# Turning the normed rows of x by transposing transfers instead of on TensorE and VectorE

**Profile.** How to read it: one execution, slowest core, us unless ns; L and a number is a source line. 1 busy time by engine, 2 the same in 40 slices (tenths; PEclk the granted TensorE clock), 3 DMA queues, 4 the chain that set the end, 5 groups by cost and what they waited for, 6 DMA issues and landing times.

```text
span 913.5 us, 13596 instructions; the slowest of 8 cores (908.5 to 913.5 us)
## 1 busy us (share of the span) xinstructions
PE 863.0 (94%) x4802; PEld 415.7 (46%) x4802; DVE 391.9 (43%) x744; ACT 354.2 (39%) x650; POOL 135.4 (15%) x162
## 2 busy tenths in 40 slices
PE   2389999999999999999999999999999999999996
PEld 1155456555444444444444444444444444444442
DVE  1256736666443545546544414433224422344112
ACT  3352346577632557853433321333113321233101
POOL 3242037887500000000010000000000000000000
PEclk9999999999999999999999999999999999999999
DMA  9899949960496256852699964201142012410021
GB/s 175 204 250 157 150 74 144 145 104 1 57 188 126 72 134 150 210 127 93 105 206 219 208 116 138 69 1 47 70 138 70 1 47 93 116 47 1 1 93 69
DMA packets 69922, 100.75 MB, mean 110 GB/s; under 512 B 19664, under 2 KB 51808, under 8 KB 69856
## 3 DMA queue, kind: packets, MB, share of 16 engines
q0 software_dynamic: 37520, 42.99, 32.6%
q1 hardware_dynamic: 32336, 56.90, 19.9%
HBM read 121.89 MB, written 16.79 MB: 152 GB/s over the span
## 4 chain that ended last, share of the span: by engine, by line
PE 87%; DMA 6%; POOL 2%; DVE 2%; issue 1%; ACT 1%; SPq 0%; DVEq 0%; POOLq 0%; ACTq 0%
PE ps L891 23%; PE ps L927 21%; PE ps L831 12%; PE ps L636 7%; PE ps L853 6%; PE ps L842 6%; PE ps L691 3%; DMA xf<-x 3%; PE ps L911 3%; DMA ada_s<-ada_w 3%; PE ps L669 1%; PE ps L625 1%; PE ps L619 1%; POOL rot L545 1%; DVE tmp L1288 0%
## 5 line engine op out<-in xcount | busy, mean ns | idle before, releaser
L927 PE MATMUL ps<-w,hidden 128*128 128x512 bf16 x896 | 194.0, 379 | 1.8 <-DVE tmp L1288 1.8
L891 PE MATMUL ps<-h2T,w 128*128 128x512 bf16 x768 | 166.2, 379 | 0.0
L927 PEld LDWEIGHTS ps<-w,hidden 128*128 128x128 bf16 x896 | 87.6, 98 | 107.7 <-issue 2.3
L1351 DVE TENSOR_TENSOR hidden<-relu 128x512 bf16<-128x512 f32 x128 | 87.7, 691 | 107.7 <-ACT relu L1092 107.7
L1092 ACT ACTIVATE relu<-ps 128x512 f32<-128x512 f32 x128 | 76.4, 597 | 137.0 <-PE ps L891 124.5
L891 PEld LDWEIGHTS ps<-h2T,w 128*128 128x128 bf16 x768 | 75.1, 98 | 90.6
L1034 ACT ACTIVATE junk<-ps 128x1024 bf16<-128x1024 f32 x32 | 32.8, 1024 | 194.5 <-PE ps L927 123.9
L1283 DVE RECIPROCAL stat<-stat 128x1 f32<-128x1 f32 x32 | 5.2, 164 | 187.6 <-ACT stat L1037 187.6
L1058 ACT ACTIVATE esc<-ps,cc 128x512 f32<-128x512 f32 x64 | 42.3, 686 | 55.1 <-PE ps L831 54.9
L831 PE MATMUL ps<-hT,gate_a 128*128 128x512 bf16 x256 | 61.8, 385 | 0.0
L831 PE MATMUL ps<-hT,gate_b 128*128 128x512 bf16 x256 | 60.5, 379 | 0.0
(11 more groups left out here) (159 smaller groups left out, 975.0 us busy)
## 6 DMA issues: line engine op xcount, KB each, us to landing
w<-w_ff POOLq DMA_DIRECT2D x16, 1024.0 KB, 14.6
xs<-x1d SPq DMA_DIRECT2D x24, 512.0 KB, 4.0
xf<-x SPq DMA_DIRECT2D x16, 512.0 KB, 9.5
xs<-x SPq DMA_DIRECT2D x16, 512.0 KB, 4.7
x1d<-xs SPq DMA_DIRECT2D x16, 512.0 KB, 3.1
out<-xs SPq DMA_DIRECT2D x16, 512.0 KB, 2.9
ada_s<-ada_w POOLq DMA_DIRECT2D x4, 1024.0 KB, 21.7
adaA<-ada_w POOLq DMA_DIRECT2D x4, 1024.0 KB, 9.7
```

The costliest lines, as they stand in the source:

```text
L891: ins = eng.matmul(ps[:, 4 + f % 2, :], lhsT=w1[s_][:, k, fo:fo + 128], rhs=h_t[:, k, :], start=k == 0, stop=k == 7)
L927: ins = eng.matmul(ps[:, yb + half, :], lhsT=hidden[f // 8][:, f % 8, tl * 128:(tl + 1) * 128], rhs=w2[s_][:, f % 4, half * 512:(half + 1) ...
L1351: eng.tensor_tensor(out=hidden[f // 8][:, f % 8, :], in0=relu_sc[min(b, 1)][f % 2][:], in1=relu_sc[min(b, 1)][f % 2][:], op=ALU.mult).then ...
```

**Starting point.**

| | us |
|---|---|
| median of 3 runs | 914.1 (914.07 to 916.7) |
| the profiled execution's own time | 914.99 |
| its span, on the slowest core | 913.5 |
| TensorE busy | 863.0 (94%) |
| VectorE busy | 391.9 (43%) |
| ScalarE busy | 354.2 (39%) |
| GpSimd busy | 135.4 (15%) |

**Reference program.**

```python
h = _rmsnorm(x, mix_pre_g[l]) * (1.0 + sc_m) + sh_m
proj = h @ w_in                      # cut into u_pool, q, k, v, g_ret, gate_logits
y = _mixer(h, ...)                   # pooling branch, retention branch, gates, w_out
x = x + gt_m * _rmsnorm(y, mix_post_g[l])
h = _rmsnorm(x, ffn_pre_g[l]) * (1.0 + sc_f) + sh_f
x = x + gt_f * _rmsnorm(jnp.square(jax.nn.relu(h @ w_ff1[l])) @ w_ff2[l], ffn_post_g[l])
```

**Change tried.** SP now turns each scaled tile by a transposing transfer from `xb` straight into `hT`. The transposes on TensorE, their PSUM banks' copies on VectorE, and the waits on both are gone. A buffer of `xb` is free when its turn has landed. On SP's queue the turns of tiles 0 to 3 stand ahead of the constants and the loads of tiles 4 to 7; from tile 4 on the load of tile t+4 stands behind the turn of tile t. `scaled` waits for the four turns of its block, and stands behind the reciprocal of its step of the u loop.

```diff
@@ sp_program
+            def x_turned(t):
+
+                q.wait_ge(sem["pool_xn"], t + 1)
+                eng.dma_start_transpose(out=hT[:, t // 4, :, (t % 4) * 128:(t % 4 + 1) * 128],
+                                        in_=xb[t % 3][:]).then_inc(sem[f"xt{t % 3}"], 16)
+
...
+            for t in range(4):
+                x_turned(t)
             q.wait_ge(sem["ada1"], 16)
             eng.dma_start(out=cb[:, 128:CB_N], in_=cb_d[:, 128:CB_N]).then_inc(sem["cb"], 16)
             eng.dma_start(out=cb2[:], in_=cb2_d).then_inc(sem["cb"], 16)
+            for t in range(4, 8):
+                x_load(t)
             for t in range(4, NT):
-                x_load(t)
+                x_turned(t)
+                if t + 4 < NT:
+                    x_load(t + 4)
@@ pool_program, normed
                 if t >= 3:
-                    q.wait_ge(sem["pe_hT"], t - 2)
+                    q.wait_ge(sem[f"xt{t % 3}"], 16 * (t // 3))
@@ pe_program
-            def x_back(t):
-                q.wait_ge(sem["pool_xn"], t + 1)
-                if t >= 2:
-                    q.wait_ge(sem["dve_hT"], t - 1)
-                transposes(psb(4 + t % 2), xb[t % 3], 8).then_inc(sem["pe_hT"], 1)
...
-            for t in range(4):
-                x_back(t)
...
-                for t_ in TAFTER.get(t, ()):
-                    x_back(t_)
@@ dve_program
-            def x_evac(t):
-                q.wait_ge(sem["pe_hT"], t + 1)
-                eng.tensor_copy(out=hT[:, t // 4, :, (t % 4) * 128:(t % 4 + 1) * 128],
-                                in_=psb(4 + t % 2).rearrange("p (c n) -> p c n", c=8)).then_inc(sem["dve_hT"], 1)
...
             def scaled(b):
 
-                q.wait_ge(sem["dve_hT"], 4 * b + 4)
+                for i in range(3):
+                    q.wait_ge(sem[f"xt{i}"], 16 * ((4 * b + 6 - i) // 3))
...
-                for t_ in TAFTER.get(t, ()):
-                    x_evac(t_)
-                    if t_ % 4 == 3:
-                        scaled(t_ // 4)
                 if t + 8 < NT:
                     x_rs(t + 8)
+                if t in (1, 5, 9):
+                    scaled(t // 4 + 1)
```

More of the change, by code:

```diff
@@ L89 @@
     "cc idb cb cf tabs poolw u g q k v ada0 ada1 ada2 ada3 adaA adaB xl0 xl1 xl2 xl3 scb eps "
-    "act_sq act_rt dve_rs pool_xn pe_hT dve_hT pe_ada dve_mod dve_am dve_u dve_h dve_tab act_sin dve_pw "
+    "act_sq act_rt dve_rs pool_xn pe_ada dve_mod dve_am dve_u dve_h dve_tab act_sin dve_pw "
     "pe_u act_u pe_pool dve_pl pe_g act_sg "
@@ L95 @@
     "dve_e dve_mg dve_yrs dve_ytmp dve_y dve_frs dve_xn dve_h2 dve_hid "
-    "h2t0 h2t1 wbp wbr ga0 ga1 gb0 gb1 wo0 wo1 scr0 scr1 coef0 coef1 stE xp0 xp1 xs0 xs1 xo0 xo1 "
+    "xt0 xt1 xt2 h2t0 h2t1 wbp wbr ga0 ga1 gb0 gb1 wo0 wo1 scr0 scr1 coef0 coef1 stE xp0 xp1 xs0 xs1 xo0 xo1 "
     "w1_0 w1_1 w1_2 w1_3 w1_4 w1_5 w1_6 w1_7 w2_0 w2_1 w2_2 w2_3 w2_4 w2_5 w2_6 w2_7"
@@ L244, in build @@
         XN0 = [xn[0], xn[1], xnE[0], xnE[1]]
-        TAFTER = {0: (4, 5), 1: (6, 7), 4: (8, 9), 5: (10, 11), 8: (12, 13), 9: (14, 15)}
         W2ORDER = (0, 2, 4, 1, 3, 6, 5, 7)
@@ L707, in scores @@
                 q.wait_ge(sem["act_qkT"], T + 1)
-                q.wait_ge(sem["dve_hT"], NT)
                 q.wait_ge(sem["dve_s"], T)
@@ L722, in crossed @@
                     q.wait_ge(sem["act_on"], T - 1)
-                else:
-                    q.wait_ge(sem["dve_hT"], NT)
                 if T > 0:
@@ L1144, in dve_program @@
                 x_rs(t)
[L1145 to L1148, removed]
             q.wait_ge(sem["cc"], 16)
```

**Forecast.** The prediction took the start, until about 67 us, as bound by the arrival of x through full DMA engines, not by TensorE. It summed 9 + 5 - 4 = 10 us, plus about 1 us for weights: 914 + 11 = 925 us, range 917 to 936.

**Effect.** The kernel now needs 4.4% more time.

| | before | after |
|---|---|---|
| median, us | 914.09 | 956.62 (950.68 to 965.41, 4 runs) |
| ratio of the times | | 1.0442, 95% interval 1.0419 to 1.0464 |
| span of the profiled execution, us | 913.5 | 949.1 |
| first silu matmul (line 691) in it, us | 88.70 | 124.05 |

The kernel is slower by 4.4%, about 40 us (0.0442 x 914). The profiled execution is the fastest of the four. Its span grew by 35.6 us, and the first silu matmul already comes 35.4 us later, so in this execution the loss lies ahead of it, in the u stage (rows loaded, normed, turned and projected to u), and nothing is won or lost behind.

What follows compares the result with a forecast made beforehand.

Steps and rivals of the forecast that it cites:

- The sign and the path of the loss: Slower, chance 0.85: transfers added to the bottleneck queue make rows and turns late, and the loss reaches the kernel's end.
- The sum: Start of the kernel, up to the first silu matmul: 9 + 5 - 4 = 10 us, and about 1 us for weights.
- Each turn holds the queue for 1.2 to 1.4 us, 5 us for each round of four.: Loads of rows t+4, asked for behind turn t: each round of four spreads by about 4 x 1.3 = 5 us.
- The two rounds that I priced at 8 to 10 us: Two gated rounds of row loads, spread by turns and held by scaling that waits for turn t-3: 8 to 10 us.
- About 1 us for weights held up by the turns.: Weight loads in the start of the kernel: held up by the turns, about 1 us lost.
- The turns land in 6 to 9 us among full engines.: Landing of a turn among full DMA engines: estimated at 6 to 9 us.
- Some 5 us at the end, less 4 us for what TensorE saves.: End of the start stretch: last turn adds 5 us; 2 us TensorE work saved, about 2 us where TensorE sets the end.
- Everything behind is a chain of TensorE, so the loss reaches the end.: Behind the start stretch: a chain of TensorE passes the whole loss on, 914 + 11 = 925 us.
- The position in the queue: Loads of rows t+4 stand behind turn t on the queue, so each round of four spreads by about 5 us.

**Why the prediction failed.**

The sign and the path of the loss (SP's queue held, rows late, turns late) were right; the size was not: 11 us forecast, 40 us measured (914.1 to 956.6 us as medians), far outside the range.

**The main cause.** Sixteen transposing transfers ("turns") of 256 KB, cut into 1,056 packets each, were put into DMA engines that were already busy with rows and weights in the u stage, the first 89 us, in which the rows are loaded, normed, turned and projected to u (share 1.05 between 54 and 67 us, with the change 1.25). Everything on SP's queue came later: the last rows were asked for at 79.2 us instead of 59.0 us, and the silu stage started at 124.05 us instead of 88.70 us. With the same transfers added to the kernel before, and TensorE still turning the rows that are used, the kernel lost 30.4 us. With plain transfers of the same bytes in 2 KB runs (contiguous pieces) in the turns' place the change lost 15.7 us, in 256 B runs 33.3 us, as transposing transfers 40.4 us. So the cutting into small packets (17.6 us) and the bytes with their place and their waits (15.7 us) are the two large parts, equal within the noise, and the transposing itself is the smallest (7.1 us, hardly more than the 6 us between executions of the changed kernel).

The 35.4 us by which the silu stage came later divide so: 7.6 us at the first four turns, 12.6 us in the two rounds of loads behind them, 2.4 us in the landing of the last rows, and 12.8 us behind these. The sum had nothing, 9 us, nothing and 1 us (5 less 4) for these, and 1 us for weights.

**"Each turn holds the queue for 1.2 to 1.4 us, 5 us for each round of four."** This step failed. The figure came from transfers of the same kind later in the kernel; the same row showed 7.5 us at most, and I left that out. In the u stage the median was 2.7 us and the largest 8.5 us. With the weight loads that follow the eighth tile moved behind the turns, the median fell to 1.6 us. The two rounds that I priced at 8 to 10 us pushed the last request back by 12.6 us (20.2 us less the 7.6 us of the next point).

**The first four turns.** The sum had no term for them. They took the queue from 12.4 to 34.4 us, and the scaling of the fourth tile, which waits 9.75 us until the first turn has landed and freed its buffer, lies within that. The loads of tiles 4 to 7, which stand behind them, were asked for from 35.5 us on instead of 27.9 us: 7.6 us. I had priced only the later rounds.

**"About 1 us for weights held up by the turns."** Weights were asked for later (g, those of the silu stage, at 75.5 us instead of 58.8 us), since GpSimd asks for them between its scalings, but no weight load stands on the changed kernel's chain of waits up to the silu stage. What counted was the reverse, the turns held up by the weights: with those loads out of the way the last turn landed after 3.1 us instead of 12.75 us.

**"The turns land in 6 to 9 us among full engines."** Measured 11.6 us as the median, 12.75 us for the last one; 3.1 us at best. The rows of the last tile took 2.4 us longer to land too (11.1 us, 8.7 before), though the median of all rows fell from 9.5 to 8.8 us.

**"Some 5 us at the end, less 4 us for what TensorE saves."** This is the term that missed by most: between the last rows and the silu stage the time grew by 12.8 us. The last turn added 10.6 us, not 5: the last tile lay turned 13.0 us after its scaling, where transposes and copies had taken 2.4 us. The saving never showed: TensorE, off its transposes, stood and waited 37.6 us for the scaled blocks of the u stage. Its granted clock, a mean of 0.67 between 60 and 90 us where it had been 1.00, means that part of the stretch ran at 1.2 instead of 2.4 GHz; eight u matmuls behind the last wait took 3.57 us, later ones 1.75 us.

**"Everything behind is a chain of TensorE, so the loss reaches the end."** Right for the profiled execution: 35.4 us at the silu stage, 35.6 us in the span. The rest of the 40 us is on the slowest cores of the other executions.

**The position in the queue** ("rows t+4 are now asked for behind turn t") was my reason for late rows. It is not the only path. With eight more buffers, and every load asked for by 43.1 us, the kernel was no faster (1.0468 of before, the change 1.0442): the turns then held the queue longer and landed later, and the work waited for their landing. Part of that wait lies in the change's own order on VectorE, which the prediction overlooked: the reciprocals of later tiles stand behind the scaling of a block whose turns must have landed. In the changed kernel itself the last tile but one is held there for 8 us, the last one for less than 1 us.

The Trainium skill says in "Advanced Engine Details and Errata", section "X-Bar Transpose (TRN2)", that transposing transfers are as fast as regular ones. Against plain transfers of the same 256 B pieces the runs nearly agree in landing (11.6 and 10.3 us); against the same bytes in 2 KB runs (7.4 us) they don't. The Trainium skill says in "DMA: Bandwidth & Descriptors", section "Why small descriptors are slow (HBM only)", that transfers within SBUF don't suffer from small pieces. Here, beside weight loads, they do: 17.6 us over 16 transfers, and the measurement decides.

What stays open: how the 15.7 us of the 2 KB transfers divide between their bytes, their place and the waits on them; whether the loss comes more from the queue held in front of the loads or from the engines themselves, since turns on a queue of their own were not tried; what an order on VectorE with the reciprocals ahead would win; and why some cores of the executions that weren't profiled took up to 15 us more than the slowest of the profiled one.

**What to carry to other kernels.**

Moving work from an engine to a transfer pays only where the DMA engines have room in that stretch: read the DMA share by stretch first, and price the transfer by rows of that stretch, not by the same kind of transfer in another; take the largest figure of a row as seriously as the median. Count its packets besides its bytes, and count what it does to everything behind it on the same queue, the first stretch included. Asking for loads earlier won nothing here, where the work behind them still waited for the transfers to land.

**What the runs showed of the hardware.**

- Issuing isn't free of the engines' load: the same transposing transfer held SP's queue for 1.2 to 8.5 us, 2.7 us as the median beside weight loads and 1.6 us with the later weight loads moved away. Plain transfers of 256 KB in 2 KB runs held it for 0.47 us.
- The hold need not fall on the transfer with the many packets: plain transfers in 256 B runs held the queue for 0.6 us, but the row loads behind them for up to 8.5 us. Eight such transfers and the eight loads between them held it for 30.4 us, eight turns and their loads for 31.5 us, eight transfers in 2 KB runs and their loads for 8.9 us.
- The extra time of SP's queue's packets over the whole span, in us of all 16 engines, rose with the delay of the silu stage in these kernels: 20 and 16.0 us for 2 KB runs, 27 and 27.7 us for 256 B runs, 35 and 35.4 us for turns (each share times its span, less 182 us before), 43 and 42.3 us for turns with the loads ahead. It is no measure of it in general: in the kernel before with unused turns it was 41 and 35.7 us, with loads ahead and six buffers 38 and 43.1 us, and with the weights behind the turns 32 and 19.4 us.
